# Two transformer blocks on one core: the order of the second expert layer's first and last products, and a narrower causal attention

## What was changed

There are three parts. In the second attention, the quarter of the scores in which all queries (rows 0 to 127) lie before all keys (128 to 255) is left out of every step. In the second expert layer, unit 0's gate and up products stand ahead of the residual's products, and VectorE makes the choice weights ahead of the rows. The last pair's gate and up weights are loaded, and its gate and up products made, ahead of the down weights and down products of the last triple. First, the attention (`norm` is false here; `both` are the two tiles with their key ranges, [0:128] and [0:256]):

```diff
+            keys = [SEQ, SEQ] if norm else [P, SEQ]
+            both = [(t, slice(0, keys[t])) for t in range(NT)]
+            rows_from = [0, 0] if norm else [0, P]
+            turned_width = NT * SEQ if norm else NT * SEQ - P
...
-                            mm = pe.matmul(bank(4 + e)[:, t * SEQ:(t + 1) * SEQ], qkT[r, p, t * P:(t + 1) * P],
-                                           qkT[r, 4 + p, :], start=True, stop=True)
+                            mm = pe.matmul(bank(4 + e)[:, t * SEQ:t * SEQ + keys[t]], qkT[r, p, t * P:(t + 1) * P],
+                                           qkT[r, 4 + p, 0:keys[t]], start=True, stop=True)
...
-                        for k in range(NT):
-                            mm = pe.transpose(bank(turned_banks[h % 2])[:, k * SEQ + t * P:k * SEQ + (t + 1) * P],
+                        for k in range(keys[t] // P):
+                            o = k * SEQ + t * P - rows_from[k]
+                            mm = pe.transpose(bank(turned_banks[h % 2])[:, o:o + P],
                                               sc[h % 4][:, t, k * P:(k + 1) * P], ident)
...
-                            mm = pe.matmul(weighed(p)[64 * e:64 * e + 64], src[:, k, 2 * HW + h * HD:2 * HW + (h + 1) * HD],
-                                           pT[h % 4][:, k], start=(k == 0), stop=(k == NT - 1))
+                            mm = pe.matmul(weighed(p)[64 * e:64 * e + 64, rows_from[k]:SEQ],
+                                           src[:, k, 2 * HW + h * HD:2 * HW + (h + 1) * HD],
+                                           pT4[h % 4][:, k * SEQ:(k + 1) * SEQ - rows_from[k]], start=(k == 0), stop=(k == NT - 1))
...
+                    for t, c in both:
+                        last = dve.scalar_tensor_tensor(s[:, t, c], dist[:, t, c], -2.0 ** -(h + 1),
+                                                        bank(4 + h % 2).rearrange("p (t s) -> p t s", t=NT)[:, t, c], ALU.mult, ALU.add)
...
+                    step(dve.tensor_tensor(diagonal(s), diagonal(s), diagonal(mask), ALU.add))
+                    for t, c in both:
+                        last = dve.tensor_reduce(nmax[:, 2 * h + t:2 * h + t + 1], s[:, t, c], AXX, ALU.max, negate=True)
```

Division and exp are split in the same way. Then the expert layer; `rows` holds the three steps taken out of `vector`:

```diff
                 step(dve.tensor_copy(rank2, ranks))
-                dve.wait_ge(*count("l1_rows", 1))
-                dve.wait_ge(*count("l1_rows1", 1))
...
-                step(dve.tensor_tensor(x_sb, x_sb, along(ln_rows["ln1_b"], NT, 1), ALU.add))
-                step(dve.tensor_scalar(residual, ident, DEEPNORM_ALPHA, None, ALU.mult))
                 dve.wait_ge(*count("r2_exp", 1))
...
                 dve.wait_ge(*count("r2_done", 1))
+                routing2.parts[1](dve)      # rows(dve)
                 either(dve, few, many)
...
-                    for u in range(2, LAST + 1):
-                        sp.wait_ge(*count("m2_in", u - 1))
-                        for e in experts_of(u):
-                            load_in(sp, e % W2_SLOTS, e)
-                        sp.wait_ge(*count("m2_down", u - 1))
-                        for e in experts_of(u):
-                            load_down(sp, e % W2_SLOTS, e)
+                    for u in range(2, LAST - 1):
+                        ins(u)
+                        outs(u)
+                    ins(LAST - 1)
+                    ins(LAST)
+                    outs(LAST - 1)
+                    outs(LAST)
...
+                def begin_sums(pe):
+                    pe.wait_ge(*count("r2_rows", 1))
+                    for j in range(4):
+                        pe.matmul(bank(j), residual, x_sb[:, j // 2, 512 * (j % 2):512 * (j % 2 + 1)], start=True, stop=False)
...
+                    for u in range(LAST):
+                        groups[u] = weights_of(u)
+                        into(u)
+                        gather_for(u + 1)
+                        if u == 0:
+                            begin_sums(pe)
+                        else:
+                            add(u - 1)
+                        turn_of(u)
+                        if u == LAST - 1:
+                            groups[LAST] = weights_of(LAST)
+                            into(LAST)
+                        out_of(u)
+                    turn_of(LAST)
+                    add(LAST - 1)
+                    out_of(LAST)
+                    add(LAST)
...
                 pe.wait_ge(*count("r2_tokens", 1))
-                pe.wait_ge(*count("r2_done", 1))
-                for j in range(4):
-                    pe.matmul(bank(j), residual, x_sb[:, j // 2, 512 * (j % 2):512 * (j % 2 + 1)], start=True, stop=False)
                 either(pe, few, many)
```

More of the change, by code:

```diff
@@ L542, in attention_by_pairs @@
             sc = [sc4[:, 512 * j:512 * j + 512].rearrange("p (t s) -> p t s", t=NT) for j in range(4)]
-            pT = [a.rearrange("p (t s) -> p t s", t=NT) for a in pT4]
             den, rden, nmax = tiny(2 * HEADS), tiny(2 * HEADS), tiny(2 * HEADS)
@@ L661, in bias @@
                     s = sc[h % 4]
-                    dve.scalar_tensor_tensor(s, dist, -2.0 ** -(h + 1), bank(4 + h % 2).rearrange("p (t s) -> p t s", t=NT),
-                                             ALU.mult, ALU.add).then_inc(inc(tag + "_biased"), 1)
-                    dve.wait_ge(*count(tag + "_biased", h + 1))
-                    step(dve.tensor_tensor(s, s, mask, ALU.add))
-                    dve.tensor_reduce(nmax[:, 2 * h:2 * h + 2], s, AXX, ALU.max, negate=True)\
-                       .then_inc(inc(tag + "_max"), 1)
+                    if norm:
+                        dve.scalar_tensor_tensor(s, dist, -2.0 ** -(h + 1), bank(4 + h % 2).rearrange("p (t s) -> p t s", t=NT),
+                                                 ALU.mult, ALU.add).then_inc(inc(tag + "_biased"), 1)
+                        dve.wait_ge(*count(tag + "_biased", h + 1))
+                        step(dve.tensor_tensor(s, s, mask, ALU.add))
+                        dve.tensor_reduce(nmax[:, 2 * h:2 * h + 2], s, AXX, ALU.max, negate=True)\
+                           .then_inc(inc(tag + "_max"), 1)
+                        return
+                    for t, c in both:
+                        last = dve.scalar_tensor_tensor(s[:, t, c], dist[:, t, c], -2.0 ** -(h + 1),
+                                                        bank(4 + h % 2).rearrange("p (t s) -> p t s", t=NT)[:, t, c], ALU.mult, ALU.add)
+                    last.then_inc(inc(tag + "_biased"), 1)
+                    dve.wait_ge(*count(tag + "_biased", h + 1))
+                    diagonal = lambda a: bass.AP(tensor=a.tensor, offset=a.offset, ap=[list(a.ap[0]), [SEQ + P, NT], [1, P]])
+                    step(dve.tensor_tensor(diagonal(s), diagonal(s), diagonal(mask), ALU.add))
+                    for t, c in both:
+                        last = dve.tensor_reduce(nmax[:, 2 * h + t:2 * h + t + 1], s[:, t, c], AXX, ALU.max, negate=True)
+                    last.then_inc(inc(tag + "_max"), 1)
                 def divide(h):
@@ L671, in divide @@
                     step(dve.reciprocal(rden[:, 2 * h:2 * h + 2], den[:, 2 * h:2 * h + 2]))
-                    dve.tensor_tensor(sc[h % 4], sc[h % 4], along(rden[:, 2 * h:2 * h + 2], SEQ, 2), ALU.mult)\
-                       .then_inc(inc(tag + "_probs"), 1)
+                    if norm:
+                        dve.tensor_tensor(sc[h % 4], sc[h % 4], along(rden[:, 2 * h:2 * h + 2], SEQ, 2), ALU.mult)\
+                           .then_inc(inc(tag + "_probs"), 1)
+                        return
+                    for t, c in both:
+                        s = sc[h % 4][:, t, c]
+                        last = dve.tensor_tensor(s, s, rden[:, 2 * h + t:2 * h + t + 1].broadcast_to([P, keys[t]]), ALU.mult)
+                    last.then_inc(inc(tag + "_probs"), 1)
                 def take_out(p):
@@ L727, in turned @@
                         act.wait_ge(*count(tag + "_weighed", h // 2 - 1))
-                    act.activation(pT[h % 4].rearrange("p t s -> p (t s)"), bank(turned_banks[h % 2]), ACT.Copy)\
+                    act.activation(pT4[h % 4][:, 0:turned_width], bank(turned_banks[h % 2])[:, 0:turned_width], ACT.Copy)\
                        .then_inc(inc(tag + "_probsT"), 1)
@@ L732, in exp @@
                     act.wait_ge(*count(tag + "_max", h + 1))
-                    for t in range(NT):
-                        ins = act.activation(sc[h % 4][:, t], sc[h % 4][:, t], ACT.Exp, bias=nmax[:, 2 * h + t:2 * h + t + 1],
+                    for t, c in both:
+                        ins = act.activation(sc[h % 4][:, t, c], sc[h % 4][:, t, c], ACT.Exp, bias=nmax[:, 2 * h + t:2 * h + t + 1],
                                              accum_out=den[:, 2 * h + t:2 * h + t + 1])
@@ L2614, in vector, with rows @@
                 dve.tensor_reduce(weight4[:, :, :, 0], by_three(late_weight), AXX, ALU.add).then_inc(inc("r2_done"), 1)
-            return Stage(tensor=tensor, vector=vector, scalar=scalar)
+            def rows(dve):
+                step = vchain(dve)
```

(62 more changed lines are left out.)

## What the kernel has to compute

```python
# causal attention of the second block, 8 heads of 64; one MOBA block covers all 256 rows here
s_own = jnp.einsum('bhqd,bhnd->bhqn', qb, k_own)
dist = tpos[:, None] - (blk * MOBA_BLOCK + offs)[None, :]
s_own = jnp.where(dist >= 0, s_own - slopes[:, None, None] * dist, NEG_INF_2)
p = jax.nn.softmax(s, axis=-1)
out = jnp.einsum('bhqn,bhnd->bhqd', p_own, v_own)
...
# end of the block: 32 experts (width 256), each row goes to two of one group
x = layer_norm(DEEPNORM_ALPHA * x + h, ln1_w, ln1_b)
hid = silu(xb @ expert_w_gate) * (xb @ expert_w_up)
yb = hid @ expert_w_down                  # times the row's weight, added per row: h
x = layer_norm(DEEPNORM_ALPHA * x + h, ln2_w, ln2_b)
```

## The kernel as it stood

| what | value |
|---|---|
| median of three runs | 1309.97 us |
| the profiled execution's own time | 1311.99 us |
| its span in the trace | 1310.1 us |
| mean granted TensorE clock | 0.94 of full speed |
| TensorE products, busy | 1108.4 us (85%) |
| VectorE, busy | 402.4 us (31%) |
| ScalarE, busy | 204.4 us (16%) |
| HBM read | 375.09 MB |
| DMA rate from 1000 us to the end, in 40 slices | 369 to 430 GB/s in most, 2 GB/s in the slice from 1070 us |

### Profiler output for the unedited kernel

One profiled execution on the slowest core, in us unless ns is written; L12 is line 12 of the kernel. 1 busy time (PEld: TensorE's weight loads), 2 busy tenths in 40 slices (PEclk: granted clock), 3 DMA queues, 4 the chain that ended last, 5 costly groups with the idle time before them and its releaser, 6 DMA issues.

```text
span 1310.1 us, 19525 instructions
## 1 busy us (share of the span) xinstructions
PE 1108.4 (85%) x8706; PEld 621.3 (47%) x8706; DVE 402.4 (31%) x792; ACT 204.4 (16%) x420; POOL 123.2 (9%) x148
## 2 busy tenths in 40 slices
PE   7999997986667676776799999999999969997975
PEld 6744554432222222222364566888877544443431
DVE  4255843110001000100138728542385241101003
ACT  3211432010000000000000013011141132221211
POOL 0010000000003890000015600000000000000000
PEclk9999997999878878888899999999999989999988
DMA  8423847999999999999942462222132969999980
GB/s 312 163 83 112 351 199 331 427 427 427 429 427 428 426 428 429 426 428 428 406 153 96 172 214 96 89 99 75 66 124 99 365 280 423 420 421 420 422 371 34
DMA packets 62407, 377.45 MB, mean 288 GB/s; under 512 B 6128, under 2 KB 7664, under 8 KB 37104
## 3 DMA queue, kind: packets, MB, share of 16 engines
q1 hardware_dynamic: 60736, 369.64, 69.3%
q10 hardware_dynamic: 1584, 6.51, 1.4%
HBM read 375.09 MB, written 1.05 MB: 287 GB/s over the span
## 4 chain that ended last, share of the span: by engine, by line
PE 57%; DMA 33%; DVE 5%; SPq 2%; ACT 2%; issue 1%; DVEq 0%; ACTq 0%
DMA arena<-in_w_expert_up 23%; PE psum L489 11%; PE psum L492 9%; DMA arena<-in_expert_w_up 6%; PE psum L2770 5%; PE psum L1370 4%; PE psum L832 3%; DMA arena<-in_w_expert_gate 3%; PE psum L2250 2%; PE psum L2335 2%; PE psum L1079 2%; PE psum L1400 2%; SPq L2684 2%; PE psum L2781 2%; PE psum L1986 1%; PE psum L2760 1%
## 5 line engine op out<-in xcount | busy, mean ns | idle before, releaser
L1370 PE MATMUL psum<-arena 128*32 128x256 f32 x2048 | 151.0, 445 | 94.4 <-DMA arena<-in_w_expert_up 56.9
L489 PE MATMUL psum<-arena 128*128 128x512 f32 x352 | 157.6, 598 | 3.2 <-ACT arena L526 1.6
L1370 PEld LDWEIGHTS psum<-arena 128*32 128x32 f32 x2048 | 70.4, 123 | 176.1 <-DMA arena<-in_w_expert_up 73.4
L1400 PE MATMUL psum<-arena 128*32 128x512 f32 x512 | 124.5, 639 | 15.3 <-DMA arena<-in_w_expert_down 9.9
L492 PE MATMUL psum<-arena 128*128 128x256 f32 x544 | 122.9, 382 | 1.0 <-ACT arena L1807 1.0
L492 PEld LDWEIGHTS psum<-arena 128*128 128x128 f32 x544 | 101.5, 189 | 16.9 <-issue 2.2
L489 PEld LDWEIGHTS psum<-arena 128*128 128x128 f32 x352 | 64.8, 190 | 81.4 <-issue 81.1
L2770 PE MATMUL psum<-arena 128*32 128x512 f32 (+2 forms) x672 | 81.9, 620 | 12.8 <-DMA arena<-in_expert_w_up 12.8
L1400 PEld LDWEIGHTS psum<-arena 128*32 128x32 f32 x512 | 32.0, 116 | 95.5 <-issue 71.3
L1431 DVE TENSOR_TENSOR arena<-arena,psum 128x256 f32<-128x256 f32 x16 | 6.8, 422 | 223.0 <-ACT arena L1414 223.0
L1538 POOL TENSOR_TENSOR arena<-arena 128x16 f32<-128x16 f32 (+6 forms) x64 | 43.6, 682 | 152.7 <-DMA arena<-in_ssm_bc 147.7
(11 more groups left out here) (478 smaller groups left out, 1241.3 us busy)
## 6 DMA issues: line engine op xcount, KB each, us to landing
arena<-in_w_expert_gate SPq DMA_DIRECT2D x32, 2048.0 KB, 25.0
arena<-in_w_expert_up SPq DMA_DIRECT2D x32, 2048.0 KB, 26.3
arena<-in_w_expert_down SPq DMA_DIRECT2D x31, 2048.0 KB, 23.9
arena<-in_w_in SPq DMA_DIRECT2D x21, 2048.0 KB, 8.9
arena<-in_expert_w_gate SPq DMA_DIRECT2D x32, 1024.0 KB, 22.8
arena<-in_expert_w_up SPq DMA_DIRECT2D x32, 1024.0 KB, 24.8
arena<-in_expert_w_down SPq DMA_DIRECT2D x32, 1024.0 KB, 24.7
arena<-in_w_out SPq DMA_DIRECT2D x4, 2048.0 KB, 7.9
```

The costliest lines, as they stand in the source:

```text
L489: mm = pe.matmul(o, lhs[:, k, sub * P:(sub + 1) * P], w[:, k, :], start=(k == 0), stop=(k == kt - 1))
L1370: mm = pe.matmul(ps[32 * c:32 * c + 32], xin[:, e, k], w[:, j, 256 * n:256 * n + 256], start=(k == 0), stop=(k == KD - 1))
L1400: mm = pe.matmul(y_ps[at:at + 32, 512 * n:512 * n + 512], hid_T4[:, j, half], w[:, j, 512 * n:512 * n + 512], start=(half == 0 and j == 0) ...
```

## Measured

New time over old: 0.990, so faster.

The kernel after takes 1296.66 us (median; 1295.83 to 1299.7), the kernel before 1309.97 us. The ratio of the two is 0.990 with a 95% interval of 0.9877 to 0.9924, that is 10 to 16 us less. The profiled executions took 1311.99 and 1297.06 us, with spans of 1310.1 and 1295.3 us: 14.8 us apart, near the long end of the interval. One further execution of the kernel before took 2829.44 us, more than twice as long as all others, and stands in none of these numbers.

The account below looks back on a forecast made before the run. The prediction took gathered rows to bound the expert layer's start, the last triple's up weights and then TensorE its end, and dense TensorE the attention; 5.4 + 5.1 + 3.0 = 13.5 us, so 1296.5 us, range 1291 to 1302.

Parts of the forecast that it names:

- Start of the layer: Start of second expert layer: unit 0's gate and up products wait only for gathered rows; later loads move up about 5.4 us.
- the allowance of 2 us for products at a low clock after the idle stretch: Start of expert layer: 2 us added because first products after an idle stretch, now unit 0's, run at low clock.
- The other allowance: Start of expert layer: 2 us added for the branch and register loads that were hidden behind the residual.
- End of the layer: End of expert layer: the pair's products fill TensorE's gaps; last addition starts near 1290.9 instead of 1295.98, 5.1 us.
- Attention: Second attention, TensorE dense: fewer transpositions, narrower weighing and scores give 1.0, 1.1 and 0.9 us, 3 us in all.
- The rival, 1316 us: Expert layer: load queue runs dry, costing some 10 us at the end and eating the gains; chance of slower 0.02.

## Afterwards

### Why the prediction came out

The forecast was 1296.5 us, as the sum of three gains: 5.4 at the start of the expert layer, 5.1 at its end, 3.0 in the attention. The measured time is 1296.66 us. The three stretches were the right ones, and what the forecast named as the bound of the two in the expert layer held. Two of the three sizes were off, in opposite directions: the start gave 1.5 us more, the attention 0.4 to 2.1 us less. That the total came within 0.2 us is luck: the interval of the measured gain reaches from 10 to 16 us, and the two traces lie 14.8 us apart.

**The main cause: the queue of weight loads starts earlier.** The forecast said that the second expert layer is paced by its loads from the first one after the gap to the last triple, and that this first load waits only for unit 0's gate and up products. In all eight traces (the two kernels and six variants with parts of the change or an added wait) the stretch between the two moments is 176.5 to 176.8 us, whatever stands ahead of it. In the whole change with only the loads held back by 7.4 us, and TensorE's order left alone, the ratio to the kernel before is not 0.990 (0.9877 to 0.9924) but 0.996 (0.9944 to 0.9976), and 7.3 us of the delay are still there at the far end. The traces give 9.8 us for the earlier start, at 1067.28 us instead of 1077.05: 6.95 from the start of the expert layer, 2.6 from the attention and 0.2 from ahead of it.

**Start of the layer: predicted 5.4 us, measured 6.95.** The forecast let unit 0's gate and up products wait for the gathered rows alone and added two allowances of 2 us. Its own terms (rows at 1060.8, 2 + 2 us, products of 7.07 us) put the end of the products at 1071.9 and give 5.1 us, where it wrote 1071.7 and 5.4. What made the term too small was the allowance of 2 us for products at a low clock after the idle stretch. They ran at a granted clock of 1.00 and took 7.07 us, because the idle stretch was now 2.75 us and not 4.79. With the same products held back until TensorE had idled 4.67 us they took 8.77 us at a mean clock of 0.81. The forecast gave the low clock to whatever stands first behind the gap, and did not see that the change shortened the gap itself. The other allowance, 2 us for the branch and the register loads, measured 1.90, and the gathering ahead took 5.47 us instead of 5.20: 5.1 + 2.0 + 0.1 - 0.3 us are the 6.95. The Trainium skill, "TensorE: Matmul & The Clock Gate", section "Part 1: The HAM clock gate (the "warmup" mystery)", says that "the default state is throttled, and activity releases the throttle"; by that rule the throttle comes back over idle time, and the products behind a gap pay for it. The traces agree for gaps of 4.2 to 4.8 us (four of four: 5.24 to 5.37 us for residual products that take 3.61 at full clock, 8.77 for gate and up products that take 7.07) and show that gaps of 2.75 to 2.80 us in the same place cost nothing (four of four at full clock). The waits for weights in the rest of the layer say the same: behind 18 waits of 0.5 to 2.2 us the 64 gate and up products took 7.07 or 7.08 us, behind 18 of 19 waits of 3.0 to 4.6 us they took 8.4 to 10.0. With the start alone changed the kernel took 1306.44 us, 2.9 to 7.1 us less than before.

**End of the layer: predicted 5.1 us, measured 5.37.** The step was that the pair's products no longer wait behind the triple's down product, its copy and its addition, but fill TensorE's gaps. Behind the last triple's gate and up products 32.50 us became 27.13, and no down product waited for its weights, which now come last. Three waits of TensorE went (0.83, 1.37 and 0.67 us), and the pair's transposition (0.73 us) now runs beside a copy. 1.7 us are the pair's down product at full clock, 3.61 instead of 5.27 us. That part isn't owed every time: in the kernel before with only the start of the layer changed the same product took 3.67 us. The last triple's own products took 0.41 us more than before (10.04 against 9.63), which leaves 4.96 us between the two traces; they took 7.07 to 10.04 us over the eight traces, so a difference of one trace against another carries up to 3 us of this. The time with the end alone changed is 1306.63 us, 1.8 to 6.6 us less. So 3.9 to 5.4 us is the honest size.

**Attention: predicted 3.0 us, measured 2.6 at best, and sometimes 0.9.** The step took a quarter of the busy times of the transpositions and of the weighing, in which neighbouring groups overlap, and took a product half as wide for half a product. From start to start a pair of heads takes 0.21 us less in each of transposition (0.87 to 0.66), weighing (1.01 to 0.80) and scores (1.06 to 0.86). Over four pairs the transpositions gave 0.84 us for the predicted 1.0 and the weighing 0.84 for 1.1. Of the scores three pairs gave 0.6 us for the predicted 0.9, and a wait of 0.20 us for VectorE ahead of one pair went with them. The first pair's scores gave nothing, since TensorE was not dense there: behind them it waits for VectorE, 1.77 us now instead of 1.56. With it came a cost that the forecast had not counted: in two of four traces the products behind that wait ran at a low clock and took 1.7 us more, while behind 1.56 us they did so in none of four. Alone the attention part gave a ratio of 0.999 (0.9977 to 1.0003). The whole change without it has 0.9922 (0.9904 to 0.994) against 0.990 (0.9877 to 0.9924), which the measurement does not tell apart. What it gives on average is open between 0.9 and 2.6 us.

**The rival, 1316 us.** The forecast's way to end slower was a load queue that runs dry, at the end of the layer or in unit 0. That would have shown as a longer stretch of loads or as a wait ahead of a down product. The stretch changed by less than 0.3 us in every variant, and such a wait stands in no trace. The residual's products do delay unit 0's down product, which started 8.4 us behind the first load instead of 5.9. It was harmless: the next loads were issued 12.1 us behind the first, and the six ahead of them, 1024 KB each at 421 GB/s, last about 15 us (an estimate from the trace's sizes and rate).

**What stays open.** The account of the gap rests on one trace in which the gap alone was lengthened on purpose, and on the waits for weights as they happened to fall. That VectorE makes the choice weights ahead of the normalised rows was never run by itself. In the kernel after, the second choice of rows is done at 1062.28 us and TensorE asks for it at 1067.2, so 4.9 us are in hand; this argues that the old order of the two on VectorE would have done as well, and isn't shown.

### What to carry to other kernels

Where a stage is paced by a queue of loads, look for the one event that starts the queue and move only that forward: work put ahead of it costs its full length, work put behind it is free as long as the queue holds enough. Fill gaps of TensorE at the end of such a stage with products whose operands have landed, and order the loads to match. Price a gap by its length as well as by what stands behind it, and cut traces at common moments before believing a difference of 0.2%: the loads' stretch agreed within 0.3 us in eight traces, where 31 executions of the kernel before spread over 8.4 us.

### What the runs showed of the hardware

- At the start of the expert layer the clock behind a gap went with the gap's length: after 2.75 to 2.80 us idle, 64 products in 7.07 us at clock 1.00, four of four; after 4.67 us, 8.77 us at 0.81; after 4.18 to 4.79 us, residual products in 5.24 to 5.37 us instead of 3.61, three of three.
- At the waits for weights in the rest of the layer, over eight traces, the same 64 products took 7.07 or 7.08 us behind all 18 waits of 0.47 to 2.23 us, and 8.36 to 10.04 us behind 18 of 19 waits of 3.04 to 4.58 us. The exception is a wait of 3.15 us in the kernel before, with 7.07 us behind it. The length does not set the price exactly: behind 4.58 us they took 8.36, behind 4.51 us 10.04.
- Elsewhere a shorter gap was enough in some executions: behind the same 1.77 us wait ahead of the narrow attention the next 24 products took 4.5 us in two executions and 6.2 us in two others (clock 0.62 over the first 4.5 us in one). What decides between them stays open; the programs are the same up to there. The same page and section of the Trainium skill calls the count of low-clock products at the start of one and the same kernel "run-variable". These four traces agree for products in a kernel's middle, with 64.69 against 66.37 us.
- A product half as wide was not half as dear here: a pair of heads' scores took 1.06 us at 256 columns and 0.86 with half of them cut to 128, where half the price for that half would be 0.80.
